# Short bf16 matmuls on constants between the fp32 matmuls of a decoder layer

### What is the reference?

```python
x = x + 0.5 * swiglu(rmsnorm(x, g_ffn1), w1_gate, w1_up, w1_down)
h = rmsnorm(x, g_mix)
z = h @ w_in                      # mLSTM q,k,v,i,f,o | attention q,k,v | two gates
...                               # mLSTM scan and dilated attention give hm, y_a
y_m = hm @ w_up_m
y_a = y_a @ w_up_a
merged = jax.nn.sigmoid(gm) * y_m + jax.nn.sigmoid(ga) * y_a
x = x + merged @ w_out
x = x + 0.5 * swiglu(rmsnorm(x, g_ffn2), w2_gate, w2_up, w2_down)
y = rmsnorm(x, g_final)
```

### What was edited?

A helper issues one bf16 matmul of the identity with its own first 16 columns, into a PSUM bank that is not in use there; nothing reads the result. In a pair it follows three of four k steps (a k step is two fp32 matmuls): 36 in all. In the own units from `("up", 0, 1)` on it follows one weight tile of eight: 80 in all over 640 tiles. Before the first pair TensorE waits for the semaphore behind which `idb` is written.

```diff
--- before.py
+++ after.py
@@ -888,6 +888,10 @@
                 pe.matmul(out, w_hi, x_lo, start=False, stop=False)
                 return pe.matmul(out, w_lo, x_hi, start=False, stop=stop)
 
+            def short_matmul(b):
+
+                pe.matmul(ps[:, b, 0:16], idb[:], idb[:, 0:16], start=True, stop=True)
+
             def norm_sum(m):
 
 
@@ -928,6 +932,8 @@
                         mm = pe.matmul(bank(gate_bank(q) + half, CW), w_first[j][:, o:o + P], xg[:, c, k, :], start=(k == 0), stop=(k == KT - 1))
                         if k == KT - 1:
                             mm.then_inc(full, 1)
+                    if k % 4 != 3:
+                        short_matmul(6)
 
             def product(f, p):
 
@@ -1120,6 +1126,8 @@
                         pe.wait_ge(*ready(k))
                     w = own_w[sl % OWN_RING][:, i * P:(i + 1) * P]
                     mm = pe.matmul(bank(b, OWN), w, operand(k), start=(k == 0), stop=(k == nk - 1))
+                    if n >= INDEX[("up", 0, 1)] and t % 8 == 3:
+                        short_matmul(5)
                 mm.then_inc(proj_full, 1)
 
             mixed_operand = lambda k: ho[:, k, :]
@@ -1290,6 +1298,7 @@
             for _ in range(WARM):
                 pe.matmul(bank(6, 2 * P), ones, con[:, 0:2 * P], start=True, stop=True)
 
+            pe.wait_ge(l8_ready, 1)
             pair(0)
             pair(1, 0)
             pair(2, 1)
```

### What did one profiled run look like?

One profiled execution on the slowest core, in us unless ns is written; L12 is line 12 of the kernel. 1 busy time (PEld: TensorE's weight loads), 2 busy tenths in 40 slices (PEclk: granted clock), 3 DMA queues, 4 the chain that ended last, 5 costly groups with the idle time before them and its releaser, 6 DMA issues.

```text
span 1245.4 us, 20989 instructions; the slowest of 8 cores (1225.3 to 1245.4 us)
## 1 busy us (share of the span) xinstructions
PE 1221.3 (98%) x8657; PEld 1166.4 (94%) x8657; DVE 531.3 (43%) x1091; ACT 352.4 (28%) x745; POOL 430.7 (35%) x323
## 2 busy tenths in 40 slices
PE   8999999999999999999999999799999999999998
PEld 5579999999999999999999999699899997999997
DVE  0689444544454445444444478303644223421101
ACT  4534313232323232323232353113122423110011
POOL 0335646464646454646464585201220000000000
PEclk8788889999999999999999998788899999888888
DMA  8000111110101110101111122011127952566663
GB/s 272 13 27 6 64 35 69 35 69 34 69 34 69 35 69 34 69 35 64 40 54 50 43 94 72 1 64 68 55 73 236 300 178 78 205 235 237 237 215 118
DMA packets 22109, 116.81 MB, mean 94 GB/s; under 512 B 2648, under 2 KB 7128, under 8 KB 9216
## 3 DMA queue, kind: packets, MB, share of 16 engines
q1 hardware_dynamic: 22016, 115.49, 27.1%
HBM read 112.03 MB, written 1.73 MB: 91 GB/s over the span
## 4 chain that ended last, share of the span: by engine, by line
PE 90%; DVE 3%; ACT 2%; DMA 2%; SPq 1%; issue 1%; POOL 0%; DVEq 0%; ACTq 0%
PE ps L887 20%; PE ps L889 19%; PE ps L888 19%; PE ps L1122 18%; PE ps L928 2%; PE ps L1056 2%; PE ps L1058 2%; PE ps L1057 2%; DMA x<-xT 1%; PE ps L1161 1%; ACT xg L1457 1%; DVE t_lo L1812 1%; DMA own_w<-ownw 1%; PE ps L1229 1%; PE ps L1146 1%
## 5 line engine op out<-in xcount | busy, mean ns | idle before, releaser
L887 PE MATMUL ps<-t_hi,r_hi 128*128 128x258 f32 x1120 | 319.3, 285 | 1.3 <-DVE aS L1900 1.3
L888 PE MATMUL ps<-t_lo,r_hi 128*128 128x258 f32 x1120 | 318.9, 285 | 0.0
L889 PE MATMUL ps<-t_hi,r_lo 128*128 128x258 f32 x1120 | 318.5, 284 | 0.0
L825 POOL TENSOR_TENSOR r_lo<-raw,r_hi 128x512 fp32r<-128x512 f32 x124 | 164.2, 1326 | 237.7 <-ACT r_hi L1495 237.7
L887 PEld LDWEIGHTS ps<-t_hi,r_hi 128*128 128x128 f32 x1120 | 215.5, 192 | 1.5 <-issue 1.5
L888 PEld LDWEIGHTS ps<-t_lo,r_hi 128*128 128x128 f32 x1120 | 215.6, 192 | 0.0
L889 PEld LDWEIGHTS ps<-t_hi,r_lo 128*128 128x128 f32 x1120 | 215.3, 192 | 0.0
L1883 DVE SCALAR_TENSOR_TENSOR x<-ps,x 128x344 f32<-128x344 f32 x264 | 135.1, 515 | 143.3 <-PE ps L889 143.0
L887 PE MATMUL ps<-act_hi,r_hi 128*128 128x344 f32 x528 | 172.4, 327 | 0.7 <-DVE x L1883 0.5
L889 PE MATMUL ps<-act_hi,r_lo 128*128 128x344 f32 x528 | 172.3, 326 | 0.0
L888 PE MATMUL ps<-act_lo,r_hi 128*128 128x344 f32 x528 | 171.3, 324 | 0.0
(11 more groups left out here) (318 smaller groups left out, 1835.5 us busy)
## 6 DMA issues: line engine op xcount, KB each, us to landing
own_w<-ownw SPq DMA_DIRECT2D x55, 1024.0 KB, 5.8
raw<-ffn SPq DMA_DIRECT2D x31, 1024.0 KB, 4.8
raw<-mixw SPq DMA_DIRECT2D x9, 1024.0 KB, 5.0
x<-xT SPq DMA_DIRECT2D x2, 1376.0 KB, 16.0
w_first<-ffn SPq DMA_DIRECT2D x8, 256.0 KB, 9.2
x<-xT SPq DMA_DIRECT2D x4, 344.0 KB, 6.8
kc<-kc_in SPq DMA_DIRECT2D x1, 1152.0 KB, 12.4
vc<-vc_in SPq DMA_DIRECT2D x1, 1152.0 KB, 19.0
```

The lines of the kernel that those rows point to most:

```text
L825: pool.tensor_tensor(flat_block(r_lo, n), source_of(n), flat_block(r_hi, n).bitcast(F32), ALU.subtract).then_inc(blk_ready, 1)
L887: pe.matmul(out, w_hi, x_hi, start=start, stop=False)
L888: pe.matmul(out, w_hi, x_lo, start=False, stop=False)
L889: return pe.matmul(out, w_lo, x_hi, start=False, stop=stop)
```

### What were the times without the change?

| what | us |
|---|---|
| time, median of 3 executions | 1202.61 |
| lowest and highest | 1202.56, 1223.91 |
| span of the profiled execution, slowest core (core 6) | 1245.4 |
| the same execution, span of core 0 | 1227.9 |
| TensorE matmul busy, core 6 | 1221.3 (98%) |
| granted TensorE clock, mean: core 0, core 6 | 0.945, 0.921 |

### What was expected?

TensorE was taken to bound both stretches. Full effect was 10 us of cost less 37 us of gain, -27 us; doubting that every stretch is cured, it took about 20 us off: 1183 us, range 1166 to 1215.

### Did it help?

The edit cost 0.58% of the run time.

Over 20 executions the changed kernel took 1212.43 us (median; lowest 1206.24) against 1203.7 us of the kernel before (20 executions, lowest 1197.69). The ratio is 1.0058, with a 95% interval of 1.0037 to 1.0079: slower, by 4 to 10 us. Ratios, and counts and medians of core spans, leave out executions in which one die ran over 1% longer than the other at a lower clock or which took over 1.5% more than the fastest (six of the changed kernel's 20), so the ratio is not the quotient of the two medians.

The account below looks back on a forecast made before the run.

Parts of the forecast that it names:

- The bound: Pairs and own units: TensorE is busy without a gap and bounds both, at a granted clock of 0.81.
- The own units' clock: Own units: short breaks keep the clock up, gaining 18 ns on each of 1280 instructions, 23 us.
- The price: Pairs and own units: 116 short matmuls, some 85 ns apart, add about 10 us on TensorE's path.
- The pairs: Pairs: some 180 instructions of 341 ns gain up to a fifth, 10 us with the waits for VectorE left in.
- The down stage and the products: First down stage: 144 instructions of 170 ns gain about 4 us; the products behind it, mostly bound by weight loads, nothing.
- The rival: Fp32 stretches: breaks of 4% leave the clock at 0.81, short matmuls are pure cost, 1213 us; no separate chance given.

Follow-up runs that it names:

- first measurement: The changed kernel, all 116 short matmuls, against the kernel before: 1212.43 us against 1203.7 us, ratio 1.0058.
- second measurement of the whole change: The changed kernel with no further edit, timed once more beside the kernel before on another chip: ratio 1.0068 (1.0039 to 1.0096).
- the pairs part alone: Against the changed kernel, the own units' short matmuls removed and the 36 in the pairs kept: ratio 1.0019 (0.9964 to 1.0073) to the kernel before.

### Why was the prediction wrong?

The prediction was 1183 us, 20 us faster; the kernel became slower by the ratio 1.0058, about 7 us. The main cause: the 80 short matmuls in the own units cost 109 ns each on the engine that sets the end, 8.7 us, and had nothing to win there, since in the usual execution the clock in that stretch is already 1.00. With these 80 alone, and none in the pairs, the kernel took 1.0056 times as long as the unchanged one (1.0028 to 1.0084).

- **The bound.** The prediction took TensorE as the bound of both stretches. True for the own units: each short matmul made the stretch longer by its own time (151.1 us without, 159.8 with 80, 186.0 with 320). Only partly true for the pairs.
- **The own units' clock, the step that failed.** The prediction read 0.81 from one profiled execution and counted 18 ns on 1280 instructions, 23 us. When the unchanged kernel was profiled again, all eight cores ran this stretch at 1.00, and of 248 core records of the unchanged kernel on that chip 244 have a mean clock that leaves room for one 160 us stretch at 0.81, where the first profile had at least two on every core. The warning was on the table: the profiled spans were 1225.3 to 1245.4 us over the cores, and the timed median 1202.6. A trace over 20 us longer than the times it stands for contained a loss that the times don't. Nor do the runs show that short matmuls would have held the clock in the own units where it falls: in two of the 20 executions of the changed kernel the four cores of one die had a mean of 0.81 to 0.82 over the whole span, own units included.
- **The price, mis-sized.** 116 short matmuls at 85 ns were to add 10 us. In the own units each costs 109 ns, for 80 of them 8.7 us in place of 6.8. In the pairs it costs about 113 ns as well, but part of that falls into waits.
- **The pairs.** The clock was to give 10 us there. On one chip the pairs' short matmuls did help to hold the clock up: it stayed up on 40 of 40 core records (five executions) with 96 of them, on 48 of 56 with the whole change (36 of them), and on 36 of 72 without any; on another it stayed up on 2 of 32 with 36 of them. But a stretch at 0.81 costs a core only 5.2 us (1200.7 against 1195.5 us), as part of what the clock gives goes into waits. Between 8 and 130 us TensorE waits 9.7 to 12.7 us in the changed kernel (for ScalarE's `rstd`, VectorE's `x` and its `aS`), against 2.9 to 5.9 us in the unchanged one, and its clock falls to 0.50 beside these waits for 6.8 to 13.7 us in sum, against 0 to 6.8.
- **The down stage and the products.** The clock was to give 4 us in the first down stage and nothing in the products. In medians over eight cores, against the second profile of the unchanged kernel, the changed one is 3.3 us ahead at the end of the pairs (79.4 against 82.7), 2.4 us after the first 144 down matmuls (107.1 against 109.5), so that stage gave nothing but lost 0.9, and 5.8 us in the products (196.0 against 201.8, and the same at 285.9 against 291.7). The products, said to gain nothing, gained the most: 169 instructions in 20 us at 1.00 against 152 at 0.81, though the weight load is busy for all 20 us in both. The prediction had compared stretches with different mixtures and taken them as bound by weight loads.
- **The rival.** The prediction's other case was that short breaks leave the clock at 0.81 and the short matmuls are pure cost, 1213 us. It named the sign, and the time is near, but only its cost half holds. In the changed kernel's own profile the clock did not stay at 0.81 in the pairs (on the other chip, with the pairs' 36 alone, it mostly did), and it had no need to rise in the own units. That the time is near is partly luck.
- **The sum as measured.** Some 5 us back at the start, 8.7 us lost at the end: about 3.5 us slower at least. In the first measurement 11 of the 14 executions compared had no core with a stretch at 0.81, and their median is 1208.9 us, 5.2 us over the 1203.7 us of before. Where the kernel before keeps its clock on a core, nothing comes back, and 8 us are left (1195.5 to 1203.5 us). The second measurement of the whole change gave 1.0068, 8 us; in three of its seven executions no core had a stretch at 0.81, and they took 1207.3 to 1209.4 us, in the other four one pair of cores still had one, and they took 1213.2 to 1219.2. Where in time those lie wasn't profiled, so that part of the difference stays open.

The Trainium skill, "TensorE: Matmul & The Clock Gate", Part 1, says that a peak-current limiter takes a whole die to 13/16 of the clock once three of its cores run dense matmuls, and holds it while the load lasts. The level agrees, 0.81. By that rule the own units, TensorE's unbroken fp32 load on all cores, would be throttled to the end in each execution; here they were in one profiled execution and at 1.00 in the next of the same kernel, and the measurement decides.

### What carries over to other kernels?

Before costing a clock, hold the profiled span against the timed median: where the trace is 2% longer, profile the unchanged kernel again, and read the mean clock of every core in the timed executions, which is there without a trace. A filler matmul is not free because it is short: this one of 16 columns cost some 110 ns between fp32 matmuls of 136 and of 344 columns alike, so it belongs only where TensorE has waits to fill, as the pairs did (96 of them, 4.1 us faster), and not in a stretch whose end is the kernel's end. Split such a change by stage: only one stage of this one had something to win.

### What did the runs show of the hardware that was not expected?

- The stretch at 0.81 has an end of its own. In both profiles of the unchanged kernel it starts 12 to 16 us into the span and ends at 175 to 177 us, some 160 us long, while TensorE was as busy behind its end as ahead of it (0.81 from 130 to 150 us, 1.00 from 190 to 210, with 20.00 us busy of 20 in both). Others found in the traces, of before in the own units (1055 to 1216 us on six cores) and of the pairs part alone (59 to 222 us), are 159 to 164 us long too, with short falls to 0.50 inside some of them. What ends them was not found.
- It can take one pair of cores. From 820 to 900 us of the second profile of before, windows of cores 1 to 3:

```profile
820.00:900.00 80.00, 80.00 (x662) 74.22 (x661) 38.36 (x72) 21.74 (x41) 13.81 (x3) 1.00 0.18 54
...
820.00:900.00 80.00, 80.00 (x594) 74.31 (x593) 32.54 (x48) 18.95 (x39) 13.70 (x3) 0.81 0.16 53
...
820.00:900.00 80.00, 80.00 (x593) 74.30 (x592) 30.42 (x46) 19.18 (x39) 13.70 (x3) 0.81 0.16 53
```

  Cores 2 and 3 spanned 1220.9 and 1220.0 us, the other six 1197.5 to 1201.7: one such stretch there costs some 20 us, against 5.2 at the start, as nothing else limits TensorE in it (80.00 us busy of 80 on all three cores, 594 instructions against 662). Cores 6 and 7 of the first profile had one from 736 to 895 us, and these are its longest spans, 1245.4 and 1240.6 us.
- Chips differ. In the compared executions of the kernel before, 0 of 248 core records on one chip had no stretch at 0.81, and 36 of 72 on another.
- At full clock a wait can cost twice. On core 0 of the changed kernel TensorE waited 3.3 us for `rstd`, and the four instructions behind it took 2.58 us, where four of the same shape took 1.40 us at 22 us:

```profile
22.02 1.40 PE L904 MATMUL ps<-sq,con 128*128 128x344 f32 x4
...
47.58 2.58 PE L904 MATMUL ps<-sq,con 128*128 128x344 f32 x4 [3.26 <-ACT rstd L1454]
```

  The clock record has 0.50, the level of 1.2 GHz, from 47.7 to 51.1 us. All eight cores have this wait (3.3 to 6.5 us) and this fall (3.4 to 10.2 us). With 96 short matmuls in the pairs and none elsewhere, neither was there on core 0, and the fall was there on one core of eight.
